# Issuing the first key weights and the last four prefix row blocks at once with the other first loads

## The edit

Two waits go: the first key weights no longer wait for row block 2, and row blocks 4 to 7 no longer wait for the first key weights. All else is as it was.

```diff
@@ pool_program, load @@
             if key == ("qk", 0):
                 e.wait_ge(*mm.at(("pK", 15)))
                 e.wait_ge(*tail_ok.at(0))
-            elif key == ("wk", 0):
-                e.wait_ge(*ld_xp[2].at(0))
             elif key == ("wk", 1):
                 e.wait_ge(*ld_xp[6].at(0))
@@ sp_program @@
         for r in range(1, 4):
             prefix_rows(r)
-        e.wait_ge(*ld_w[0].at(("wk", 0)))
         for r in range(4, 8):
             prefix_rows(r)
```

## The computation

```python
def trunk_layer(x, s_gla, s_conv, w_in, w_a2, b_a, ...):
    h = rmsnorm(x, g_norm1)
    z = h @ w_in
    q, k, v, g, a_lr, glu_a, glu_b, gate_a, gate_b = jnp.split(z, split_idx, axis=-1)
    log_a = jax.nn.log_sigmoid((a_lr @ w_a2 + b_a).astype(jnp.float32)) / GLA_GATE_TAU
    ...
    o, s_gla_new = gla_chunked(q, k, v, log_a, s_gla)
    ...
```

## Baseline

| what | value |
|---|---|
| median of 3 runs | 2803.55 us (2795.86 to 2805.66) |
| the profiled execution's own time | 2794.24 us |
| span of the profiled core | 2792.6 us |
| spans of the 8 cores | 2770.6 to 2792.6 us |
| PE busy | 2635.4 us (94%) |
| DVE, ACT busy | 1082.8 us (39%), 709.3 us (25%) |
| wslot<-w_in, 2048 KB, median from issue to landing | 18.8 us |

### Profiler output for the unedited kernel

One profiled execution on the slowest core, in us unless ns is written; L12 is line 12 of the kernel. 1 busy time (PEld: TensorE's weight loads), 2 busy tenths in 40 slices (PEclk: granted clock), 3 DMA queues, 4 the chain that ended last, 5 costly groups with the idle time before them and its releaser, 6 DMA issues.

```text
span 2792.6 us, 46010 instructions; the slowest of 8 cores (2770.6 to 2792.6 us)
## 1 busy us (share of the span) xinstructions
PE 2635.4 (94%) x17308; PEld 1296.2 (46%) x17308; DVE 1082.8 (39%) x1775; ACT 709.3 (25%) x1324; POOL 171.6 (6%) x183
## 2 busy tenths in 40 slices
PE   4999989798987999999999999999999999999998
PEld 2344544444444444555554444454444444444443
DVE  4343254353533111122214342247254462644625
ACT  4443243344455000121127600130100101010013
POOL 0000111111111000000000000000000000000000
PEclk9999999999998999999999999999999999999999
DMA  9398267758656544887773456545543534535433
GB/s 229 44 173 137 47 151 151 151 154 171 150 161 166 92 67 62 151 161 149 146 157 61 105 108 132 80 84 91 89 63 63 89 61 72 80 61 81 71 61 128
DMA packets 225748, 310.60 MB, mean 111 GB/s; under 512 B 9552, under 2 KB 169040, under 8 KB 220641
## 3 DMA queue, kind: packets, MB, share of 16 engines
q0 software_dynamic: 161712, 163.65, 39.2%
q1 hardware_dynamic: 63823, 144.03, 16.8%
HBM read 399.74 MB, written 48.74 MB: 161 GB/s over the span
## 4 chain that ended last, share of the span: by engine, by line
PE 86%; DMA 6%; ACT 3%; DVE 2%; issue 2%; SPq 0%; DVEq 0%; ACTq 0%
PE bank L854 66%; DMA S0q<-sg_in 2%; PE bank L1044 2%; PE tbank L1044 2%; PE bank L1202 2%; PE tbank L1032 2%; PE bank L1032 2%; PE bank L1011 2%; PE tbank L1011 2%; PE bank L1299 1%; DMA S0z<-sg_in 1%; DMA m_x<-x_main 1%; DMA S0p<-sg_in 1%; PE bank L1235 1%; DMA p_x<-x_pre 1%
## 5 line engine op out<-in xcount | busy, mean ns | idle before, releaser
L854 PE MATMUL bank<-hfT,wslot 128*128 128x512 bf16 (+1 forms) x3072 | 473.8, 317 | 0.0
L854 PE MATMUL bank<-hT,wslot 128*128 128x512 bf16 (+1 forms) x2368 | 436.1, 346 | 0.1
L854 PE MATMUL bank<-wslot,fT 128*128 128x512 bf16 x1920 | 422.0, 379 | 0.0
L2278 DVE TENSOR_TENSOR x<-bank,x 128x512 f32<-128x512 f32 x480 | 330.6, 691 | 92.7 <-DVE x L2278 60.9
L854 PEld LDWEIGHTS bank<-hfT,wslot 128*128 128x128 bf16 x3072 | 230.5, 98 | 244.0 <-issue 2.9
L854 PEld LDWEIGHTS bank<-hT,wslot 128*128 128x128 bf16 x2368 | 202.3, 98 | 226.4 <-issue 5.8
L854 PEld LDWEIGHTS bank<-wslot,fT 128*128 128x128 bf16 x1920 | 186.9, 98 | 225.9 <-issue 3.3
L1800 ACT ACTIVATE xs<-bank 128x512 f32<-128x512 f32 (+1 forms) x192 | 84.2, 471 | 797.5 <-PE bank L854 796.2
L2266 DVE SCALAR_TENSOR_TENSOR fT<-bank,xs 128x512 bf16<-128x512 f32 (+1 forms) x192 | 97.1, 533 | 372.9 <-ACT xs L1800 372.8
L2388 POOL DMA_DIRECT2D wslot<-w_in x70 | 69.2, 990 | 850.6 <-PE bank L1235 305.0
L854 PE MATMUL bank<-oT,wslot 128*128 128x512 bf16 (+1 forms) x768 | 118.6, 317 | 0.0
(11 more groups left out here) (270 smaller groups left out, 2804.3 us busy)
## 6 DMA issues: line engine op xcount, KB each, us to landing
wslot<-w_ff POOLq DMA_DIRECT2D x31, 2048.0 KB, 15.8
wslot<-w_in POOLq DMA_DIRECT2D x16, 2048.0 KB, 18.8
u<-ub SPq DMA_DIRECT2D x256, 100.0 KB, 6.1
wslot<-w_in POOLq DMA_DIRECT2D x18, 1024.0 KB, 15.1
wslot<-w_in POOLq DMA_DIRECT2D x36, 512.0 KB, 10.8
S0p<-sg_in SPq DMA_DIRECT2D x32, 512.0 KB, 6.0
sg_s<-S0p SPq DMA_DIRECT2D x32, 512.0 KB, 5.1
S0q<-sg_in SPq DMA_DIRECT2D x24, 512.0 KB, 6.0
```

The costliest lines, as they stand in the source:

```text
L854: ins = e.matmul(out, lhsT=l, rhs=r, start=(i == 0), stop=(i == n - 1))
L2278: e.tensor_tensor(out=x1[tb][:, cg * 512:(cg + 1) * 512], in0=pbank[B.of[key]], in1=x1[tb][:, cg * 512:(cg + 1) * 512], op=ALU.add).then_i ...
```

## Expected

The prediction took the arrival of the first row blocks to bound the first 50 us. Removed waits gave about 0 and contention cost 6 us: 2803.5 + 6 = 2810 us, range 2799 to 2820.

## Measured

The kernel now needs 0.59% more time.

| | before | after |
|---|---|---|
| median of 7 runs each | 2798.58 us | 2817.64 us |
| ratio, 95% interval | | 1.0059 (1.0042 to 1.0075) |
| profiled execution, span of its slowest core | 2792.6 us (core 1) | 2809.7 us (core 0) |
| mean of the 8 spans in the profiled execution | 2782.7 us | 2799.7 us |

The kernel became slower, by 0.59%: 16.5 us of 2799. On both sides a few runs in which the cores of a die had a lower clock count in the median but not in the ratio.

A forecast was written before the change was run, and what follows sets the result against it.

The forecast's parts named there:

- Both removed waits give back about 0: First 50 us: neither the first key weights nor row blocks 4 to 7 are waited for, so about 0 us gained.
- The DMA engines are already full, so what the change adds is contention: DMA engines at 10 to 15 us: share already 0.99 with only rows and constants moving, so earlier loads add contention.
- If the rows keep most of the engines, the weights land at up to 54 us: First key weights: landing at up to 41 + 13 = 54 us, their product 10 us late, costing 5 us.
- The sum: Whole kernel: 6 us of loss added to 2803.5 us, giving 2810 us.
- perhaps 4 us later: Row block 3's landing: perhaps 4 us later if rows keep most engines; blocks 1 to 3 up to 12 if shared evenly.
- 4.8 us of slack before block 4's transposes: TensorE after the first key product: 4.8 us idle until 52.71 us, waiting for block 4's norm, absorbs part of the delay.
- Everything behind is released by TensorE, so the delay stays: After the first key product: later work is released by TensorE, so the delay, taken as 6 us, remains.
- The rival way: First four units: early weights and rows remove TensorE gaps, some 10 us, to 2794 us; faster by over 0.5%: 0.06.

## Review

### Why the prediction had the direction right and the size too small

The main cause: issued with everything else, the first key weights compete packet for packet with a row queue that has work until 60 us, and land at 62 us where they had landed by 41.7. Beside the rows the weights move 164 packets in 5 us, alone 702. TensorE waits for them for 16 us. With the wait of the last four row blocks put back alone, the first key product starts at 46.5 us again (before 44.0, changed 62.1, means of the cores), and the kernel takes 1.0026 (1.0010 to 1.0041) of the time before, where the changed one takes 1.0059 (1.0042 to 1.0075). With the wait of the weights put back alone it stays at 60.7 us, and the kernel takes 1.0039 (1.0019 to 1.0059). So the wait whose removal makes TensorE idle is that of the rows for the weights. Putting it back gives back somewhat more than half of the lost time; the rest is the open point at the end of this section.

Point by point:

- "Both removed waits give back about 0": right. The loads that go out earlier were not waited for before, and no engine starts earlier for them: with the weights sent at once and the last four row blocks held again, nothing waits for the weights, and the first key product still starts 2.5 us later than before.
- "The DMA engines are already full, so what the change adds is contention": right. Their share was 0.99 at 10 to 15 us before and 1.01 after.
- "If the rows keep most of the engines, the weights land at up to 54 us": this is the step that was mis-sized. The sum put only the last four row blocks, 13 us, ahead of the weights. It left out what stands behind them in the same queue: three constants and two main row blocks, issued by 34 us, the main rows first read at 161.5 us. With these held until the weights were in, the first key product started at 51.4 us; without, at 62.1. So 10.7 of the 18.1 us of delay there were not in the sum. For the four blocks alone the forecast of up to 54 was close.
- Block 3 "perhaps 4 us later", or up to 12 us with equal shares: the first was about right. On core 1 block 3 landed 18.5 us after its issue at 4.5 us before and 23.1 us after its issue at 4.9 us now, 5 us later; the first low-rank product, which needs it, started 2.1 us late in the mean. The rows keep 72% of the engines' time, because turns go by packets and theirs are seven times as large.
- "4.8 us of slack before block 4's transposes": about right. Of 18.1 us at the first key product 14.0 were left at the second low-rank projection, although that first product ran slower, 5.11 us in place of 3.63: TensorE had idled for 16 us, and on the same core (core 1) its granted clock was 0.50, the 1.2 GHz level, from 50 to 60 us.
- "Everything behind is released by TensorE, so the delay stays": right. It was 14.9 us as the attention began and 17.0 in the mean of the spans.
- The sum was therefore 6 us where 16.5 were measured. The time lay within the range of 2799 to 2820, in part by luck: the sum began at 2803.5 us, the median of three runs, 5 us above the median of seven, and 16.5 us on top of 2803.5 would have been the upper end itself. The chance of 0.11 for a loss over 0.5% rested on the missing 10 us and was too low.
- The rival way, that TensorE would run without its gaps to 2794 us, needed the weights and the last four row blocks early together. The weights came late, and no run had both early, so nothing of it was seen or tried.

One thing stays open. With the rows' wait put back, the kernel still takes 1.0026 (1.0010 to 1.0041), while only 1.5 us are seen before the attention stage. The rest lies in that stage: its mean length is 565.7 us in the trace of before and 568.0 to 569.2 in those of the five other kernels, while single cores of one trace differ by over 10 us. Whether it is scatter was not tried.

### What to carry to other kernels

A wait between two loads can be a priority. Here the engines were full, and without the wait the load that was needed first got every other turn beside rows whose packets were seven times as large: 60 us from issue to landing in place of some 20. Sharing with the first row blocks alone it was still in time; what it could not bear was a row queue that kept being refilled. To price a load that is issued earlier, list all that will then stand in the other queue until it lands, also what isn't needed for long, and count packets, not bytes.

### What the runs showed of the hardware that was not expected

The two queues alternated so exactly that their packet counts agree to 1% in the same 5 us: 164 against 164 with packets of 7.3 and 1.0 KB, 277 against 275 with 3.6 and 1.0 KB, the rows loaded in halves. From 10 to 55 us of the changed kernel they are 1712 and 1712 on core 1, and agree within 1% on each of the 8 cores. The DMA view of that stretch, core 1:

```profile
q1 hardware_dynamic: 1712, 9.89, 69.6%
q0 software_dynamic: 1712, 1.75, 30.8%
```

The columns are packets, MB and the share of the 16 engines' time; q1 carries the rows, q0 the weights. Weights that move 702 packets in 5 us alone fell to 164 beside rows, while rows fell from 217 to 164. In all the engines moved 274 GB/s so, less than rows alone (316 GB/s) and more than weights alone (144 GB/s).
